# Expert weights of the first mixture in granules of 1 MB instead of 512 KB

**Profiler page.** The page is one execution under the profiler, slowest core; times in us unless marked ns, Lnnn a source line. Parts: engine busy times, 40 slices in busy tenths (PEclk is TensorE's granted clock), DMA queues, the critical chain, the costliest instruction groups (busy, mean ns, idle before and its releaser), DMA issues.

```text
span 2268.8 us, 75562 instructions
## 1 busy us (share of the span) xinstructions
PE 2076.5 (92%) x34388; PEld 1802.8 (79%) x34388; DVE 620.6 (27%) x1477; ACT 407.6 (18%) x816; POOL 11.8 (1%) x20
## 2 busy tenths in 40 slices
PE   4967999999999999999999999999979977999996
PEld 3856888878547899999898989999878666777875
DVE  2577553341452201010101010101043463322223
ACT  2032000020453111011111111111123322111111
POOL 0000000000010000000000000000000000000000
PEclk8969999999889899999999999999999987899998
DMA  9353988644465599999999999999962010699993
GB/s 361 136 185 135 347 299 327 230 166 138 168 253 191 198 395 335 393 345 394 385 394 390 394 393 393 394 393 393 394 250 75 1 38 1 244 410 408 408 395 152
DMA packets 253003, 640.83 MB, mean 282 GB/s; under 512 B 15104, under 2 KB 21376, under 8 KB 247680
## 3 DMA queue, kind: packets, MB, share of 16 engines
q1 hardware_dynamic: 252080, 634.93, 74.4%
q10 hardware_dynamic: 848, 4.84, 0.6%
HBM read 638.68 MB, written 1.05 MB: 282 GB/s over the span
## 4 chain that ended last, share of the span: by engine, by line
PE 69%; DMA 20%; DVE 5%; ACT 2%; SPq 2%; issue 1%; DVEq 0%; POOLq 0%; POOL 0%; ACTq 0%
PE psum L736 23%; DMA ring<-in_moe_w_up 13%; PE psum L502 9%; DMA ring<-in_w_up 6%; PE psum L644 3%; PE psum L653 3%; PE psum L629 3%; PE psum L839 3%; PE psum L716 2%; SPq L2245 2%; PE psum L486 1%; PE psum L1225 1%; PE psum L830 1%; PE psum L462 1%; PE psum L1075 1%; PE psum L789 1%
## 5 line engine op out<-in xcount | busy, mean ns | idle before, releaser
L736 PE MATMUL psum<-uT,ring 128*64 128x80 f32 (+1 forms) x14336 | 563.3, 237 | 23.3 <-DMA ring<-in_moe_w_up 21.2
L736 PEld LDWEIGHTS psum<-uT,ring 128*64 128x64 f32 x14336 | 532.4, 137 | 52.3 <-DMA ring<-in_moe_w_up 36.7
L736 PE MATMUL psum<-arena,ring 128*64 128x80 f32 (+1 forms) x7168 | 270.0, 236 | 0.6 <-issue 0.6
L736 PEld LDWEIGHTS psum<-arena,ring 128*64 128x64 f32 x7168 | 264.3, 137 | 0.8 <-issue 0.8
L1729 DVE TENSOR_TENSOR arena<-arena,psum 128x288 f32<-128x288 f32 x56 | 25.4, 454 | 729.2 <-PE psum L736 729.2
L1367 ACT ACTIVATE arena<-psum 128x384 f32<-128x384 f32 x56 | 27.5, 490 | 696.4 <-PE psum L736 696.4
L1582 DVE SCALAR_TENSOR_TENSOR arena<-ring,cact,arena 128x512 f32<-128x512 f32 x168 | 126.3, 752 | 6.0
L502 PE MATMUL psum<-uT,ring 128*128 128x256 f32 (+1 forms) x496 | 110.8, 383 | 3.6 <-ACT uT L1276 3.6
L502 PEld LDWEIGHTS psum<-uT,ring 128*128 128x128 f32 (+1 forms) x496 | 94.1, 191 | 21.8 <-issue 8.3
L644 PE MATMUL psum<-uT,ring 128*128 128x256 f32 x352 | 80.2, 387 | 10.2 <-DMA ring<-in_ffn_w_gate 10.2
L502 PE MATMUL psum<-arena,ring 128*128 128x256 f32 x384 | 84.5, 380 | 4.9 <-ACT arena L1276 3.6
(11 more groups left out here) (408 smaller groups left out, 2098.2 us busy)
## 6 DMA issues: line engine op xcount, KB each, us to landing
ring<-in_moe_w_gate SPq DMA_DIRECT2D x224, 512.0 KB, 10.9
ring<-in_moe_w_up SPq DMA_DIRECT2D x224, 512.0 KB, 9.6
ring<-in_moe_w_down SPq DMA_DIRECT2D x224, 512.0 KB, 11.1
ring<-in_w_ada SPq DMA_DIRECT2D x36, 2048.0 KB, 14.2
ring<-in_w_up SPq DMA_DIRECT2D x19, 2048.0 KB, 11.3
ring<-in_w_down SPq DMA_DIRECT2D x19, 2048.0 KB, 9.9
ring<-in_w_gate SPq DMA_DIRECT2D x19, 2048.0 KB, 10.6
ring<-in_ffn_w_gate SPq DMA_DIRECT2D x5, 2048.0 KB, 8.0
```

The lines of the kernel that those rows point to most:

```text
L736: mm = pe.matmul(out(HD * hc), w[:, c0 + HD * hc:c0 + HD * hc + HD], x, skip_group_check=True, **kw)
```

**Timings so far.**

| what | value |
|---|---|
| time, median of 3 | 2270.45 us |
| the profiled execution's own time | 2271.01 us |
| its span | 2268.8 us |
| TensorE busy | 2076.5 us (92%) |
| matmuls of the first mixture (L736), two largest groups | 563.3 + 270.0 us |
| share of DMA in the chain that ended last | 20% |
| loads of gate, up and down of the first mixture | 224 each, 512 KB |
| granted TensorE clock, mean | 0.955 |

**Reference program.**

```python
def swiglu(u, wg, wu, wd):
    return (jax.nn.silu(u @ wg) * (u @ wu)) @ wd

def moe_swiglu(u, w_router, wg, wu, wd):
...
    vals, idx = lax.top_k(logits, TOP_K_EXPERTS)
    w = jax.nn.softmax(vals, axis=-1)
...
    for e in range(N_EXPERTS):
        y = y + gate[:, e:e + 1].astype(xf.dtype) * swiglu(xf, wg[e], wu[e], wd[e])
    return y.reshape(bsz, seq, d)
```

**Patch.** A granule of the first mixture becomes 1 MB: four blocks of 128 gate or up rows instead of two, two blocks of down rows instead of one. The number of landing semaphores falls from 12 to 6, and waits, counts and reissues follow. The matmuls and their order stay as they are, and so do the bytes.

```diff
-        mix = [Mix("m1", E1, F1, 96, 12, posi[:, 0:64], 80), ...
+        mix = [Mix("m1", E1, F1, 96, 6, posi[:, 0:64], 80), ...
...
                         for k in range(KT):
-                            if k % 2 == 0:
-                                pe.wait_ge(M.land[k // 2], n * 16 + 16)
+                            if k % 4 == 0:
+                                pe.wait_ge(M.land[k // 4], n * 16 + 16)
...
-                            if k % 2:
+                            if k % 4 == 3:
                                 mm.then_inc(M.g, 1)
                         for k in range(KT):
-                            if k % 2 == 0:
-                                pe.wait_ge(M.land[4 + k // 2], n * 16 + 16)
+                            if k % 4 == 0:
+                                pe.wait_ge(M.land[2 + k // 4], n * 16 + 16)
...
-                            if k % 2:
+                            if k % 4 == 3:
                                 mm.then_inc(M.u, 1)
                         for f in range(4):
...
-                            pe.wait_ge(M.land[8 + f], n * 16 + 16)
+                            if f % 2 == 0:
+                                pe.wait_ge(M.land[4 + f // 2], n * 16 + 16)
...
-                            mm.then_inc(M.dn, 1)
+                            if f % 2:
+                                mm.then_inc(M.dn, 1)
...
             def granule(e, c, i):
...
-                r, j = i // 4, i % 4
+                r, j = i // 2, i % 2
...
-                    w = w[:, 2 * P * j:2 * P * j + 2 * P, 512 * c:512 * c + 512]
-                    dst = slot_view(M.slots[r], KT, 512)[:, 2 * j:2 * j + 2, :]
+                    w = w[:, 4 * P * j:4 * P * j + 4 * P, 512 * c:512 * c + 512]
+                    dst = slot_view(M.slots[r], KT, 512)[:, 4 * j:4 * j + 4, :]
                 else:
-                    w = w[:, 512 * c + P * j:512 * c + P * j + P, :]
-                    dst = slot_view(M.slots[r], 4, D)[:, j:j + 1, :]
+                    w = w[:, 512 * c + 2 * P * j:512 * c + 2 * P * j + 2 * P, :]
+                    dst = slot_view(M.slots[r], 4, D)[:, 2 * j:2 * j + 2, :]
...
-                return (M.g, M.u, M.dn)[i // 4], q * (4 * M.CH) + (4 * c + i % 4 + 1)
+                return (M.g, M.u, M.dn)[i // 2], q * (2 * M.CH) + (2 * c + i % 2 + 1)
...
-                    for i in range(12):
+                    for i in range(6):
                         sp.wait_ge(*granule_used(q, c, i))
                         granule(e, c + 1, i)
```

More of the change, by code:

```diff
@@ L218, in __init__ @@
                 self.ytA, self.ytV, self.tr = sem(f"{tag}_sums_low"), sem(f"{tag}_sums_high"), sem(f"{tag}_transposed")
-        mix = [Mix("m1", E1, F1, 96, 12, posi[:, 0:64], 80), Mix("m2", E2, F2, 64, 3, posi[:, 64:128], 0)]
+        mix = [Mix("m1", E1, F1, 96, 6, posi[:, 0:64], 80), Mix("m2", E2, F2, 64, 3, posi[:, 64:128], 0)]
         by_token = sq.rearrange("p a n -> p (a n)").rearrange("p (t n) -> p t n", t=NT)
@@ L1365, in first_mixture @@
                         n = q * CH + c
-                        act.wait_ge(M.g, n * 4 + 4)
+                        act.wait_ge(M.g, n * 2 + 2)
                         act.activation(M.silu[:, 0, :], psum[:, 0, 0:4 * N], ACT.Silu).then_inc(M.sg, 1)
-                    act.wait_ge(M.dn, q * (4 * CH) + 4 * CH)
+                    act.wait_ge(M.dn, q * (2 * CH) + 2 * CH)
                     act.activation(M.sums[:, 0:4, :], psum[:, 2, 0:4 * N].rearrange("p (k n) -> p k n", k=4),
@@ L1729, in first_mixture @@
                         tt(M.hidden[:, 0, 0:3 * N], M.silu[:, 0, 0:3 * N], psum[:, 1, 0:3 * N], ALU.mult).then_inc(M.hid, 1)
-                        dve.wait_ge(M.u, n * 4 + 4)
+                        dve.wait_ge(M.u, n * 2 + 2)
                         tt(M.hidden[:, 0, 3 * N:4 * N], M.silu[:, 0, 3 * N:4 * N], psum[:, 0, 4 * N:5 * N],
@@ L1733, in first_mixture @@
                     dve.wait_ge(M.v, q * STEPS + STEPS)
-                    dve.wait_ge(M.dn, q * (4 * CH) + 4 * CH)
+                    dve.wait_ge(M.dn, q * (2 * CH) + 2 * CH)
                     dve.tensor_copy(M.sums[:, 4:8, :], psum[:, 3, 0:4 * N].rearrange("p (k n) -> p k n", k=4)).then_inc(M.ytV, 1)
@@ L2249, in granule_used @@
                 M = mix[0]
-                return (M.g, M.u, M.dn)[i // 4], q * (4 * M.CH) + (4 * c + i % 4 + 1)
+                return (M.g, M.u, M.dn)[i // 2], q * (2 * M.CH) + (2 * c + i % 2 + 1)
             M = mix[0]
             CH = M.CH
-            for i in range(12):
-                if i % 4 == 0:
-                    sp.wait_ge(*freed[occupant[M.slots[i // 4]]])
+            for i in range(6):
+                if i % 2 == 0:
+                    sp.wait_ge(*freed[occupant[M.slots[i // 2]]])
                 granule(0, 0, i)
@@ L2278, in _ @@
                 occupant[M.slots[r]] = f"first{r}"
-                freed[f"first{r}"] = granule_used(last, CH - 1, 4 * r + 3)
+                freed[f"first{r}"] = granule_used(last, CH - 1, 2 * r + 1)
             for n in names[AFTER_MOE1:]:
```

**Predicted.** It took TensorE to bind the two 96-column tiles and the weight stream the six of 80. Later buffers, +7.5 us, and a better rate, -8.5 us, summed to -1 us: 2269 us, 8 times in 10 within 2256 to 2280.

**After the run.** The kernel needs nearly the same time, 0.24% more.

The change made the kernel slower by a quarter of a per cent: 2277.02 us against 2273.06 us, medians of 17 runs each, ratio 1.0024 with a 95% interval of 1.0016 to 1.0033, which is +3.6 to +7.5 us. The profiled execution took 2276.21 us.

A forecast was written before the change was run, and what follows sets the result against it.

The forecast's parts named there:

- Which engine binds where: First mixture: two 96-column tiles bound by TensorE at 111.03 us, untouched; six 80-column tiles bound by the weight stream, 112 us each.
- The later return of buffers: At turns between 80-column tiles, buffers come free later: 1.3 us more at each of five, 1 us at the end, +7.5 us.
- the doubled read of the last down granule: At a tile's end, TensorE's read of the last down granule lasts 32 matmuls longer, 35 ns each, 1.1 us.
- one hole in the stream, at the up buffers: At a turn, the first up granule comes free another 0.3 us later, as four blocks must be read instead of two.
- The rate: First mixture's weight loads: 1 MB could give back 2.6%, about 17 us of 670; half was counted, -8.5 us.
- The way to the slower side: Weight stream stays at 394 GB/s and turns cost their full price: 2278 us; slower by over 0.2% had chance 0.28.

**Why the prediction was wrong.**

The prediction was 2269 us, a gain of 1 us, as the sum of a loss and a larger gain; the kernel became slower by a ratio of 1.0024 (1.0016 to 1.0033), at 2277.02 us. The main cause is the larger granule, the piece of weights that is loaded, waited for and given back as one. With it TensorE ends each tile later and gives its first weight buffers back later, so that the weight stream, which binds the tiles of 80 columns, stands still longer at each turn, the stretch between the matmuls of two tiles: in the turn shown it lost 1.8 us instead of 0.5 us, and a tile went from 112.13 to 113.18 us. Over six such tiles the mixture grew by 6.85 us. The waits are enough to bring this about: with loads and frees still of 512 KB and TensorE alone waiting for two granules at a time, the kernel was slower by a ratio of 1.0039 (1.0026 to 1.0053) and the mixture grew by 9.6 us. With buffers alone given back in pairs the time could not be told from that of before (1.0006, 0.9993 to 1.0018), and the mixture grew by 3.2 us.

**Which engine binds where: right.** The prediction said that tiles of 96 columns are bound by TensorE and would not change, and that those of 80 columns are bound by the stream. The two wide tiles take 111.03 us of matmuls each before and after; the added time is in the six others (1.15, 0.68, 1.17, 1.31, 1.03 and 1.51 us).

**The later return of buffers, predicted at +7.5 us: near in size, 6.85 us, and that in part by luck.** The prediction took 1.1 us for a later end of the tile and 0.3 us for the first up buffer, and then counted 1.3 us, not their sum of 1.4, at each of five turns and 1 us at the end. The first five of the six tiles grew by 5.34 us together, where it had 6.5, and the last by 1.51. The end of a tile came 0.97 us later behind the last up landing (7.55 against 6.58 us), the first up reissue another 0.27 us later (8.49 against 8.22 us from the tile's start).

Two parts of the mechanism were not as told. First, the later end was put down to the doubled read of the last down granule. With the down loads put back to 512 KB, the end still came at 7.41 us and the mixture still grew by 7.0 us: behind the last up landing there are now 80 up matmuls instead of 56, and then the same 128 down matmuls, and in neither kernel does the trace show TensorE waiting for a down load. The doubled read of down would have been enough by itself: with only down at 1 MB TensorE did wait for the last down granule, and the mixture grew by 8.2 us. Each half alone is enough, so there is no undoing half of this change. Second, the prediction saw one hole in the stream, at the up buffers. There are two: the first gate buffer comes back 2.1 us later, counted from the last up landing (19.63 against 17.54 us, of which 0.97 is the later end and 1.1 the read of four blocks instead of two, for which the prediction had no term).

The hole at the gate buffers can be estimated from rows. At the last up landing of a tile the stream still has four times 2 MB to bring without any release in the next tile, 8.39 MB, 21.3 us at 394 GB/s. A single load of 512 KB landed in 3.7 us at the shortest, one of 1 MB in 5.0 us; less their flow of 1.33 and 2.66 us, a load on an empty queue needs by this estimate about 2.4 us more than its flow. The gate reissue plus 2.4 us gives 19.9 us before, inside the 21.3, and 22.0 us after, outside. That is a hole of 0.7 us by the estimate; 1.1 us was seen. The Trainium skill, in "DMA: Bandwidth & Descriptors", section "Anatomy of one DMA — SWDGE (gpsimd) path", gives a DMA of that other path a fixed part of about 2.0 us beside its bytes; the 2.4 us here are near it. The estimate leaves something out: where TensorE only waits in pairs, the first gate reissue comes 18.5 us behind the last up landing, which with the 2.4 us is inside the 21.3, and the trace still lost about 0.7 us there (slices of 222 and of 307 to 372 GB/s).

**The rate, predicted at -8.5 us: this step failed; the gain is zero.** The prediction read 394 GB/s here against 408 to 410 GB/s in the second mixture, where loads are of 2 MB, and put half of the difference down to the number of loads. A chunk whose loads are queued takes 15.96 us with loads of 512 KB and 15.95 us with 1 MB. The two rates that the average hides stand side by side in the kernel before, at one load size. GB/s in slices of 3 us from 1300 to 1420 us, the kernel before and then the kernel after:

```profile
GB/s 385 388 398 408 391 388 386 395 406 398 386 388 386 404 407 388 323 400 409 408 391 387 387 393 407 400 386 388 385 407 404 389 387 387 397 408 393 387 387 391
```

```profile
GB/s 407 389 388 387 395 407 397 386 387 387 408 404 388 386 388 400 412 251 399 301 400 410 400 391 385 390 400 407 391 386 386 394 408 397 387 386 388 406 406 386
```

In both, outside the turns, the rate goes between 385 to 389 and 404 to 408 GB/s in the rhythm of a chunk. The packets that the queue moved say which weights these are. Four stretches, the kernel before from 1393.5 to 1402.5 and from 1404 to 1408 us, then the kernel after from 1402 to 1411 and from 1412 to 1416 us:

```profile
DMA packets 1805, 3.48 MB, mean 386 GB/s; under 512 B 107, under 2 KB 107, under 8 KB 1805
DMA packets 446, 1.63 MB, mean 408 GB/s; under 512 B 48, under 2 KB 48, under 8 KB 446
```

```profile
DMA packets 1749, 3.48 MB, mean 387 GB/s; under 512 B 48, under 2 KB 48, under 8 KB 1749
DMA packets 417, 1.64 MB, mean 411 GB/s; under 512 B 16, under 2 KB 16, under 8 KB 417
```

Without those under 512 B, the packets of the slow stretches hold 2 KB each (3.48 MB in 1698 and 1701), those of the fast ones 4 KB (1.63 MB in 398, 1.64 MB in 401). In the kernel a gate or up load reads runs of 512 floats, 2 KB, and a down load runs of 1024 floats, 4 KB. So down loads of 512 KB already flowed at the rate that the prediction credited to loads of 2 MB, and the size of a load made no difference to either rate. The second mixture, from which the prediction took its higher rate, differs in the packets too; from 2061 to 2067 us of the kernel before:

```profile
DMA packets 175, 2.61 MB, mean 434 GB/s; under 512 B 16, under 2 KB 16, under 8 KB 16
```

Here 159 packets hold 2.61 MB, 16 KB each. So the rate went with the packet and not with the load; as no run here changed the length of a run of bytes alone, that the packet is the cause is not shown. The Trainium skill, in "DMA: Bandwidth & Descriptors", section "Bandwidth", advises, from transfers issued on GpSimd, to batch to at least 1 MiB; this trace shows no gain from it where the next loads are already queued, and there the measurement decides.

**The way to the slower side: it is what happened.** The prediction named it, "the rate stays at 394, since the bytes per row do not change, and the turns cost their full price", at 2278 us, and gave slower by over 0.2% a chance of 0.28. The time was in the range, the direction was not: the sum carried a gain that the trace of the kernel before could have refused, by a look at the stream in slices shorter than a chunk and at the size of its packets.

What is not settled: in its one trace, waiting in pairs alone, with twelve loads per chunk, made a tile 0.6 us longer than the whole change did (113.78 against 113.18 us; three of its four tiles took 113.37 to 113.71 and one 114.47). Whether six loads of 1 MB give something back, through fewer issues or a fuller queue, was not tried apart.

**What to carry to other kernels.**

In a ring without a second copy, such as this one, the granule decides how late the consumer finishes behind the last landing and how late the first buffer goes back. Here the queue held 21.3 us of work at the last up landing of a tile, and the first buffer came back after 17.5 us before and 19.6 us after; with so little left over, twice the granule turned into idle time of the stream. Before a larger load is credited with a higher rate, look at the rate in slices shorter than one kind of load, and at the packets: an average over two kinds says nothing about the size. And two causes that meet at the same end need not add: larger gate and up loads alone cost the mixture 7.0 us, larger down loads alone 8.2 us, both together 6.85 us.

**What the runs showed of the hardware that was not expected.**

Loads of 512 KB and of 1 MB, queued one behind the other, flow alike: the gate and up weights, in packets of 2 KB, at 386 and 387 GB/s in the stretches shown, the down weights, in packets of 4 KB, at 408 and 411 GB/s. SyncE's issue of an up load of 512 KB took 418 ns in the median and 2396 ns at the longest; of 1 MB, 373 and 1450 ns.
